# Norms by products with a diagonal of token scales, and a stage's first units with high parts first

**Trace summary.** The page is one execution under the profiler, slowest core; times in us unless marked ns, Lnnn a source line. Parts: engine busy times, 40 slices in busy tenths (PEclk is TensorE's granted clock), DMA queues, the critical chain, the costliest instruction groups (busy, mean ns, idle before and its releaser), DMA issues.

```text
span 1414.2 us, 26104 instructions
## 1 busy us (share of the span) xinstructions
PE 1342.9 (95%) x10471; PEld 1211.0 (86%) x10471; DVE 935.9 (66%) x1362; ACT 742.6 (53%) x1155; POOL 47.2 (3%) x89
## 2 busy tenths in 40 slices
PE   7999988999989889999989999999999998999998
PEld 6878877999978869999968987999987877899997
DVE  7988876777776756777764667555556756555554
ACT  5854226555565655555564635444444654544443
POOL 6000001000000000000000000100001000000000
PEclk9999999999999989999999999999999999999999
DMA  9511038555554127555636544556554550355550
GB/s 275 184 52 33 19 96 284 188 178 178 183 175 149 60 91 264 181 178 180 202 126 201 183 142 159 179 185 195 184 179 149 179 179 1 122 190 195 178 178 31
DMA packets 136844, 222.30 MB, mean 157 GB/s; under 512 B 6281, under 2 KB 107889, under 8 KB 136496
## 3 DMA queue, kind: packets, MB, share of 16 engines
q1 hardware_dynamic: 134464, 214.32, 46.5%
q0 software_dynamic: 2144, 6.61, 1.5%
q10 hardware_dynamic: 144, 0.06, 0.0%
HBM read 219.90 MB, written 1.05 MB: 156 GB/s over the span
## 4 chain that ended last, share of the span: by engine, by line
PE 87%; DVE 7%; ACT 3%; issue 2%; DMA 0%; ACTq 0%; DVEq 0%
PE ps L512 84%; PE ps L838 1%; DVE ulo L498 1%; DVE x_sb L1948 1%; DVE xn_lo L1936 1%; DVE scratch L2377 0%; ACT uhi L490 0%; PE ps L1219 0%; DVE xs L1924 0%; ACT scratch L1447 0%; DMA scratch<-in_mu 0%; DVE x_sb L1954 0%; ACT xn_hi L1478 0%; PE ps L1015 0%; DVE scratch L1981 0%
## 5 line engine op out<-in xcount | busy, mean ns | idle before, releaser
L498 DVE TENSOR_TENSOR ulo<-raw,uhi 128x1024 fp32r<-128x1024 f32 x395 | 482.3, 1225 | 352.9 <-ACT uhi L490 352.3
L490 ACT ACTIVATE uhi<-raw 128x1024 fp32r<-128x1024 f32 x395 | 417.6, 1060 | 418.5 <-PE ps L512 417.6
L512 PE MATMUL ps<-xn_hi,uhi 128*128 128x256 f32 x1472 | 418.2, 284 | 2.2 <-DVE xn_lo L1936 1.7
L512 PE MATMUL ps<-xn_lo,uhi 128*128 128x256 f32 x1472 | 416.7, 283 | 0.0
L512 PE MATMUL ps<-xn_hi,ulo 128*128 128x256 f32 x1472 | 416.6, 283 | 0.0
L512 PEld LDWEIGHTS ps<-xn_hi,uhi 128*128 128x128 f32 x1472 | 282.6, 192 | 5.8 <-issue 1.9
L512 PEld LDWEIGHTS ps<-xn_lo,uhi 128*128 128x128 f32 x1472 | 282.6, 192 | 1.7
L512 PEld LDWEIGHTS ps<-xn_hi,ulo 128*128 128x128 f32 x1472 | 282.5, 192 | 0.0
L512 PE MATMUL ps<-uhi,xm_hi 128*128 128x512 f32 x512 | 200.5, 392 | 2.9 <-DVE xm_lo L2325 1.1
L512 PE MATMUL ps<-ulo,xm_hi 128*128 128x512 f32 x512 | 199.9, 391 | 0.0
L512 PE MATMUL ps<-uhi,xm_lo 128*128 128x512 f32 x512 | 159.1, 389 | 0.0
(11 more groups left out here) (295 smaller groups left out, 1261.3 us busy)
## 6 DMA issues: line engine op xcount, KB each, us to landing
raw<-in_mlp_w SPq DMA_DIRECT2D x64, 1024.0 KB, 5.3
raw<-in_w_up SPq DMA_DIRECT2D x44, 1024.0 KB, 5.1
raw<-in_w_down SPq DMA_DIRECT2D x22, 1024.0 KB, 4.9
raw<-in_gmlp_w_in SPq DMA_DIRECT2D x16, 1024.0 KB, 5.3
raw<-in_fox_w_in SPq DMA_DIRECT2D x16, 1024.0 KB, 5.2
raw<-in_w_rkv SPq DMA_DIRECT2D x12, 1024.0 KB, 6.2
raw<-in_gmlp_w_out SPq DMA_DIRECT2D x8, 1024.0 KB, 4.9
raw<-in_w_q SPq DMA_DIRECT2D x4, 1024.0 KB, 5.3
```

The source lines that it names most:

```text
L490: nc.scalar.activation(ring_unit(uhi, m, n), raw_unit(n, j), ACT.Copy).then_inc(hi_done, 1)
L498: nc.vector.tensor_tensor(ring_unit(ulo, m, n), raw_unit(n, j), ring_unit(uhi, m, n).bitcast(F32), ALU.subtract).then_inc(lo_done, 1)
L512: return nc.tensor.matmul(o, l, r, start=start, stop=stop, skip_group_check=True)
```

**Old kernel.**

| | before |
|---|---|
| median of 3 runs, us | 1416.57 (1416.51 to 1419.28) |
| profiled execution, us | 1415.92, span 1414.2 |
| mean granted TensorE clock | 0.984 |
| TensorE matmul, busy | 1342.9 us (95%), 10471 instructions |
| TensorE weight load, busy | 1211.0 us (86%) |
| VectorE, busy | 935.9 us (66%) |
| ScalarE, busy | 742.6 us (53%) |
| chain of waits, by engine | PE 87%, DVE 7%, ACT 3%, issue 2% |
| chain of waits, transposes of the norms (L838) | 1.1% |

**Task.**

```python
def rms_norm(x, g):
    xf = x.astype(jnp.float32)
    y = xf * lax.rsqrt(jnp.mean(xf * xf, axis=-1, keepdims=True) + RMS_EPS)
    return (y * g.astype(jnp.float32)).astype(x.dtype)

x = x + rms_norm(h, norm_g[l, 1])
h = conv_ffn(rms_norm(x, norm_g[l, 2]), w_up[l], conv_w[l], conv_b[l], w_down[l])
...
h = rms_norm_2(x, mlp_norm_g[i])
x = x + sqrelu_mlp(h, mlp_w1[i], mlp_w2[i])
```

**Change tried.** The norm no longer multiplies the tokens by their scale on VectorE. VectorE writes a 128x128 diagonal of the scales, and TensorE multiplies each block of `x_sb` with that diagonal in fp32, which transposes and scales at once. The first unit of a stage (and, in stages that accumulate by tokens, its first eight or sixteen units) multiplies with the high input first, waiting for high parts only, and then with the low input, waiting for low parts.

```diff
+        def scale_diag(tok):
+            return xs[:, tok, 0:P]
...
+        def u_unit_first(pe, m, o, mhi, mlo, n0, hi_split, lo_split):
+
+            pe.wait_ge(lo_done, m + 1)
+            wh, wl = (b[:, m % RING, :].rearrange("p (k c) -> p k c", c=128) for b in (uhi, ulo))
+            for k in range(NF):
+                pe.wait_ge(hi_split, n0 + k + 1)
+                mm(o, wh[:, k, :], mhi[:, k, :], k == 0, False)
+                mm(o, wl[:, k, :], mhi[:, k, :], False, False)
+            for k in range(NF):
+                pe.wait_ge(lo_split, n0 + k + 1)
+                last = mm(o, wh[:, k, :], mlo[:, k, :], False, k == NF - 1)
+            return last.then_inc(unit_done, 1)
+
+        def d_unit(pe, m, lhi, llo, first, final, i=None, base=0, n0=None):
...
+            if n0 is not None:
+                pe.wait_ge(xhi_done, n0)
             for tok in range(NT):
                 t = slice(P * tok, P * tok + P)
                 for half in range(2):
                     c = slice(512 * half, 512 * half + 512)
                     mm(acc(tok, half, base), lhi[:, t], wh[:, c], first, False)
                     mm(acc(tok, half, base), lhi[:, t], wl[:, c], False, False)
...
+            if n0 is not None:
+                pe.wait_ge(xlo_done, n0)
+                for tok in range(NT):
+                    t = slice(P * tok, P * tok + P)
+                    for half in range(2):
+                        c = slice(512 * half, 512 * half + 512)
+                        last = mm(acc(tok, half, base), llo[:, t], wh[:, c], False, final)
...
-            def norm(n, e):
+            def norm(n):
 
                 for tok in range(NT):
-                    pe.wait_ge(xs_done, 3 * n + tok + 1)
+                    pe.wait_ge(xs_done, NT * n + tok + 1)
                     for b in range(4):
-                        if tok == 1 and b == 2:
-                            pe.wait_ge(xs_done, 3 * n + 3)
                         for f in range(2):
                             c = (2 * b + f) * P
-                            last = nc.tensor.transpose(bank(b, P, T * f + P * tok), xs[:, tok, c:c + P], ident[:, :])
+                            last = mm(bank(b, P, T * f + P * tok), x_sb[:, tok, c:c + P], scale_diag(tok), True, True)
                         if tok == 1:
                             last.then_inc(tr_done, 1)
...
                     step(nc.vector.reciprocal(stat[:, 4 + tok:5 + tok], stat[:, 2 + tok:3 + tok]))
-                    for c in ((slice(0, D),), (slice(0, D // 2), slice(D // 2, D)))[tok]:
-                        TS(xs[:, tok, c], x_sb[:, tok, c], stat[:, 4 + tok:5 + tok], None, ALU.mult).then_inc(xs_done, 1)
+                    TS(scale_diag(tok), ident[:, :], stat[:, 4 + tok:5 + tok], None, ALU.mult).then_inc(xs_done, 1)
```

More of the change, by code:

```diff
@@ L512, in mm, with u_unit @@
             return nc.tensor.matmul(o, l, r, start=start, stop=stop, skip_group_check=True)
-        def u_unit(pe, m, o, mhi, mlo, i=None, first_split=None, split_done=xlo_done):
+        def u_unit(pe, m, o, mhi, mlo, i=None):
             u = 0 if i is None else 12 * i
@@ L518, in u_unit @@
             for k in range(NF):
-                if first_split is not None:
-                    pe.wait_ge(split_done, first_split + k + 1)
                 wh, wl = (b[:, m % RING, 128 * k:128 * k + 128] for b in (uhi, ulo))
@@ L525, in u_unit @@
             return last.then_inc(unit_done, 1)
-        def d_unit(pe, m, lhi, llo, first, final, i=None, base=0):
+        def u_unit_first(pe, m, o, mhi, mlo, n0, hi_split, lo_split):
[10 more added lines that the diff above has]
+        def d_unit(pe, m, lhi, llo, first, final, i=None, base=0, n0=None):
             u = 0 if i is None else 12 * i
@@ L537, in d_unit @@
                     mm(acc(tok, half, base), lhi[:, t], wl[:, c], False, False)
-                for half in range(2):
-                    c = slice(512 * half, 512 * half + 512)
-                    last = mm(acc(tok, half, base), llo[:, t], wh[:, c], False, final)
+                if n0 is None:
+                    for half in range(2):
[5 more added lines that the diff above has]
+                    t = slice(P * tok, P * tok + P)
+                    for half in range(2):
+                        c = slice(512 * half, 512 * half + 512)
+                        last = mm(acc(tok, half, base), llo[:, t], wh[:, c], False, final)
             return last.then_inc(unit_done, 1)
@@ L561, in d_last_pair, with d_gemm @@
                         last.then_inc(tok_ps, 1)
-        def d_gemm(pe, name, lhi, llo, nk=NF, base=0, before=None, by_token=False):
+        def d_gemm(pe, name, lhi, llo, nk=NF, base=0, before=None, by_token=False, n0=None):
             m0 = unit0(at[name])
@@ L567, in d_gemm @@
                     before(k)
-                d_unit(pe, m0 + k, lhi[:, k, :], llo[:, k, :], k == 0, k == nk - 1, base=base)
+                d_unit(pe, m0 + k, lhi[:, k, :], llo[:, k, :], k == 0, k == nk - 1, base=base,
+                       n0=None if n0 is None else n0 + k + 1)
             if by_token:
@@ L827, in gated_transposes, with proj @@
                 last.then_inc(tr_done, 1)
-            def norm(n, e):
+            def norm(n):
                 for tok in range(NT):
-                    pe.wait_ge(xs_done, 3 * n + tok + 1)
+                    pe.wait_ge(xs_done, NT * n + tok + 1)
                     for b in range(4):
-                        if tok == 1 and b == 2:
-                            pe.wait_ge(xs_done, 3 * n + 3)
                         for f in range(2):
                             c = (2 * b + f) * P
-                            last = nc.tensor.transpose(bank(b, P, T * f + P * tok), xs[:, tok, c:c + P], ident[:, :])
+                            last = mm(bank(b, P, T * f + P * tok), x_sb[:, tok, c:c + P], scale_diag(tok), True, True)
                         if tok == 1:
                             last.then_inc(tr_done, 1)
-            def proj(name, q0, mhi, mlo, pairs=4, first_split=None, split_done=xlo_done, between=None,
+            def proj(name, q0, mhi, mlo, pairs=4, n0=None, hi_split=xhi_done, lo_split=xlo_done, between=None,
                      last=None):
@@ L853, in proj @@
                     for j in range(2):
-                        u_unit(pe, m0 + 2 * q + j, bank(4 + (q0 + q) % 4, T, T * j), mhi, mlo,
-                                      first_split=first_split if q == 0 and j == 0 else None,
-                                      split_done=split_done)
+                        o = bank(4 + (q0 + q) % 4, T, T * j)
+                        if n0 is not None and q == 0 and j == 0:
+                            u_unit_first(pe, m0, o, mhi, mlo, n0, hi_split, lo_split)
+                        else:
+                            u_unit(pe, m0 + 2 * q + j, o, mhi, mlo)
             def vectors(groups, b):
@@ L883, in _ @@
             vectors([0], 4)
-            norm(0, 0)
+            norm(0)
             l1a, l2, l1g = (raw[:, n % RAW, :] for n in special[0:3])
@@ L905, in before_last_r @@
                 pe.wait_ge(lora_done, 2)
-            proj("r", 0, xn_hi, xn_lo, first_split=0, split_done=rlo_done, last=before_last_r)
+            proj("r", 0, xn_hi, xn_lo, n0=0, hi_split=rhi_done, lo_split=rlo_done, last=before_last_r)
             pe.wait_ge(landed[special[1] % RAW], landed_at(special[1]))
@@ L1129, in up @@
                         for j in range(2):
-                            u_unit(pe, m + 2 * part + j, bank(4 + 2 * (p % 2) + part, T, T * j),
-                                   xn_hi, xn_lo, i, split if p == 0 and part == 0 and j == 0 else None)
+                            o = bank(4 + 2 * (p % 2) + part, T, T * j)
+                            if p == 0 and part == 0 and j == 0:
+                                u_unit_first(pe, m, o, xn_hi, xn_lo, split, xhi_done, xlo_done)
+                            else:
+                                u_unit(pe, m + 2 * part + j, o, xn_hi, xn_lo, i)
                 def down(q, i=None):
@@ L1156, in conv_ffn @@
                     down(q)
-            norm(1, 2)
+            norm(1)
             conv_ffn(0, 8)
-            norm(2, 3)
+            norm(2)
             m = unit0(at["kvd"])
@@ L1165, in _ @@
                 pe.wait_ge(lo_done, m + e + 1)
-                pe.wait_ge(xlo_done, 8 * 2 + 2 * e + 2)
                 wh, wl = (b[:, (m + e) % RING, :].rearrange("p (k c) -> p k c", c=512) for b in (uhi, ulo))
@@ L1169, in _ @@
                     k = 2 * e + j
+                    pe.wait_ge(xhi_done, 8 * 2 + k + 1)
                     for tok in range(NT):
@@ L1173, in _ @@
                         mm(o, xm_hi[:, k, t], wl[:, j, :], False, False)
-                        last = mm(o, xm_lo[:, k, t], wh[:, j, :], False, k == NF - 1)
+                for j in range(2):
+                    k = 2 * e + j
+                    pe.wait_ge(xlo_done, 8 * 2 + k + 1)
+                    for tok in range(NT):
```

(28 more changed lines are left out.)

**Predicted.** TensorE's products before each norm's first bank were taken to bound: 1.5 us lost in four norms, 0.5 to 1 in three, none in one, 6 to 8 less high-parts gains, so 6 us more: 1422.5 us, range 1414.5 to 1427.5.

**After the run.** Change in run time: +0.49%.

| | before (measured again beside it) | after |
|---|---|---|
| median, us | 1416.42 (18 runs) | 1423.47 (18 runs, 1418.51 to 1427.75) |
| ratio | | 1.0049, 95% interval 1.0039 to 1.0059 |
| profiled execution, us | 1415.92, span 1414.2 | 1422.87, span 1421.1 |
| mean granted TensorE clock | 0.984 | 0.982 |
| TensorE matmul, busy | 1342.9 us, 10471 instructions | 1359.6 us (96%), 10599 instructions |

The change costs 7 us. One of the 18 runs before took 2658.83 us and is left out of the ratio. TensorE has 128 more instructions, one for each of the 8 x 16 blocks: the products are 256 records where the transposes were 128. VectorE is 8.4 us less busy and TensorE 16.7 us more.

The account below looks back on a forecast made before the run.

Parts of the forecast that it names:

- The price of a product: In the norms, an fp32 product is two records, about 0.24 us at full clock, twice a transpose's 0.11 us.
- 0.2 was estimated: In the norm, VectorE's 0.75 us pass over 1024 columns becomes one over 128 columns, estimated at 0.2 us.
- The half clock: Most norms were taken to run at clock 0.50 like the last; ten products 4.6 us, ten transposes 2.3 us.
- 1.75 was forecast: In norms at half clock, the first bank comes 2.3 us later, less a 0.55 us earlier start: 1.75 us later.
- four times 1.5 us was forecast: About 1.5 us lost in each of four norms at the low clock.
- The last norm: Last norm: granted clock 0.50, TensorE waits 2.18 us, a transpose takes 0.23 us; most norms taken to be like it.
- two such norms and the first with 0.5 to 1 us each: Beyond the four low-clock norms, two more and the first lose 0.5 to 1 us each.
- the other side which the prediction named: Denser products keep TensorE at 1.00; first bank 0.55 us earlier in seven norms, 1412.5 us; faster given 0.15.
- High parts first: In the first units, multiplying high parts first gives back about 0.3 us a norm in some norms.

**Why the prediction was right.**

**The main cause.** An fp32 product is two records of TensorE where a transpose is one, and ten of them stand before the first whole bank. With the products alone put in the kernel took 1425.69 us, 9.2 us above before; with a plain transpose in place of each product (the token scales left out), all else as in the change, it took 1411.67 us, 4.9 us below. The prediction had 6 us of loss, and 7 us were measured (1423.47 against 1416.42 us), by this mechanism.

**The price of a product.** The prediction took two records for a product from the attention's rows and 0.24 us at full clock. The trace after the change has 256 records for 128 products, and 32 of them take 3.84 us at a granted clock of 1.00, 0.24 us a product. The Trainium skill says of the transpose mode that it is 4 times faster for FP32 (TensorE: Matmul & The Clock Gate, Terms). This case's traces agree that it is faster and not on the size: 0.24 us a product against 0.11 us of loads for a transpose, both at a clock of 1.00, is a factor of 2.2. The diagonal took 0.29 us where 0.2 was estimated, so TensorE started 0.47 us earlier and not 0.55.

**The half clock.** The prediction read the clock of 0.50 from one norm and took most others for like it. It was so in the four norms in which TensorE had waited 4.5 us (5.0 to 5.3 us before), and there the first bank came 1.76 to 1.78 us later than before, where 1.75 was forecast; their four stretches became 1.54, 4.55, 1.53 and 1.25 us longer. Of the 4.55 us, 1.83 lie between the stream update and the third unit of `kvd`; nearly all of the rest is in the attention itself, whose code is unchanged. With 1.83 us counted there, the four stretches lost 6.15 us, where four times 1.5 us was forecast. What the half clock costs was shown by filling the wait: with sixteen products of the identity ahead of each of these norms the clock was 1.00, ten products took 2.3 us in place of 4.5, the first bank came after 4.27 us in place of 6.4, and the kernel took 1415.96 us, no more than before. The kernel before ran these four norms at 0.50 too, and no run fills its waits; so it is not shown how much of the 7.5 us is the loss undone, and how much a gain that was open to the kernel before as well.

**The last norm was wrong, and favourably.** The prediction named the last norm as one at the half clock and charged two such norms and the first with 0.5 to 1 us each. After the change TensorE waited 1.71 us there in place of 2.18, the clock stayed at 1.00, the first bank came after 4.21 us where it had come after 4.53, and the stretch became 0.56 us shorter (185.95 to 185.39). The norm before the forgetting attention came out even (4.23 to 4.21 us). The term fails because a clock read from one execution was taken as a property of the norm: with the order as the only change, and so with the norm of the kernel before, the first bank of the last norm came after 4.23 us in place of 4.53.

The shorter wait alone does not keep the clock up. With a plain transpose in place of each product TensorE waits 1.71 us ahead of each of the last three norms as well, but it is done with the first token tile in 1.09 us and waits again for the second diagonal. The last norm of that kernel:

```profile
1225.02 1.09 PE L861 MATMUL ps<-ident,x_sb 128*128 128x128 f32 x8 [1.71 <-DVE xs L1956]
1226.65 1.54 PE L861 MATMUL ps<-ident,x_sb 128*128 128x128 f32 x8 [0.54 <-DVE xs L1956]
```

The clock fell in two of the three norms, to 0.71 and 0.83 on average over these stretches:

```profile
873.35:876.10 2.75, 2.18 (x16) 1.74 (x17) 1.58 (x3) 1.67 (x5) 0.00 (x0) 1.00 0.00 0
1058.30:1062.00 3.70, 3.12 (x17) 2.89 (x18) 2.02 (x5) 2.37 (x7) 0.00 (x0) 0.71 0.00 0
1225.00:1228.20 3.20, 2.64 (x18) 2.41 (x18) 1.79 (x4) 2.12 (x6) 0.00 (x0) 0.83 0.00 0
```

With products TensorE works on for 3.84 us without a second wait, and the clock was 1.00 in all nine such norms of the three kernels that have them. That is the other side which the prediction named, denser products that keep TensorE at 1.00: it held in these three norms and not in the four with the longer waits.

**High parts first gave more.** The forecast was about 0.3 us in some norms. Measured was about 2.4 us as the only change (ratio 0.9983, interval 0.9971 to 0.9994), and 2.2 us on top of the products. Part of it can be seen: the first squared-ReLU net became 0.24 us shorter with the order alone, and beside the products the order made both these nets shorter, by 0.25 and 0.23 us, each time with the first bank no earlier. (The second net became 0.28 us shorter with the order alone, but its first bank also came 0.30 us earlier there, so that is no measure of the order.) The largest piece shows in the first stage. With the products alone TensorE waits for low parts in the first unit of `r`, and its granted clock falls after a wait of 1.34 us. The stretch in the kernel with the products alone, then in the full change:

```profile
20.00:30.00 10.00, 8.25 (x51) 7.59 (x49) 10.00 (x19) 4.23 (x6) 5.68 (x12) 0.83 0.97 264
```

```profile
20.00:30.00 10.00, 9.84 (x75) 9.09 (x74) 10.00 (x21) 6.25 (x9) 9.30 (x8) 1.00 0.76 213
```

At the same time into the kernel TensorE is busy 9.84 us with high parts first and 8.25 us without, at clocks of 1.00 and 0.83. The kernel before waits for low parts there too, at most 0.46 us at once; it is busy 9.54 us of this stretch at a clock of 1.00. In the chain of waits the group of 56 records that follows the first stage's projections starts at 60.64 us with the products alone, at 57.88 us in the full change, at 57.83 us before and at 57.30 us with the order alone. That is 2.8 us given back in one stage beside the products, but 0.5 us without them. Where the rest of the 2.4 us lies with the order alone was not settled: the stretches with the attentions spread by more than that.

**The sum came out near for partly other reasons.** The forecast's terms, four of 1.5 us and three of 0.5 to 1 us, add up to 7.5 to 9 us and not to the 6 to 8 that it wrote down. Four norms lost what was forecast. Of the three that ran at the full clock after the change, the nets behind two became no longer (185.44 to 185.37 and 185.95 to 185.39 us), and the attention behind the third spreads too much to say. The first norm was charged with 0.5 to 1 us; by the group of 56 records it cost 2.8 us with the products alone (60.64 against 57.83 us), and nothing was left of that in the full change (57.88). The order gave back about 2 us; and in the profiled execution the part from the third unit of `kvd` through `q` and the attention to the next stream update ran 93.92 us where it had run 91.20, 2.7 us longer, part of it at the half clock. The windows after its last heads, before and after the change:

```profile
498.00:503.00 5.00, 4.97 (x22) 4.16 (x21) 2.27 (x5) 0.00 (x0) 0.00 (x0) 0.66 0.01 3
```

```profile
499.00:504.00 5.00, 5.00 (x21) 4.61 (x20) 2.24 (x5) 0.00 (x0) 0.00 (x0) 0.50 0.00 0
```

The code is the same and TensorE is busy throughout, but at 0.50 in place of 0.66. This part took 91.28 us with the products alone, 92.51 with the order alone, 92.57 with plain transposes and 91.23 with the waits filled. So the 2.7 us do not come with the products; whether the new order has a hand in them, one execution of each kernel does not settle.

**What to carry to other kernels.**

A transpose by a product with a diagonal folds a scaling in for nothing only where TensorE has time to spare: in fp32 it was two records against one, and where TensorE comes out of a wait it may run them at half clock, so count records at the clock of that stretch before moving work from VectorE. Let first units wait only for what is ready first; it was worth 2 us here, by itself or with the products. If TensorE waits some microseconds ahead of short work on the critical path, idle products in that wait can keep the clock up: here they took 7.5 us off the changed kernel.

**What the runs showed of the hardware that was not expected.**

A norm does not have its own clock: the norm before the last net ran at 0.53 before and at 1.00 after the change, with TensorE's wait at 2.18 and 1.71 us. With 2.18 us the first bank of the last three norms came after 3.99, 4.23 and 4.53 us; with 1.71 us and products it came after 4.20 to 4.21 us in all nine such norms of the three kernels with products, at 1.00; with 1.71 us and plain transposes the clock fell in two of three. So the length of the wait does not settle it: what TensorE does behind the wait counts too. The Trainium skill says that the gate knows two ratios, half and full (TensorE: Matmul & The Clock Gate, Part 1, What's actually happening). The stretches above agree, at 0.50 or 1.00 where they lie in one state, and show the values between, such as 0.66, where a stretch holds both.

Waits on low parts cost little in the first stage of the kernel before, where the longest was 0.46 us and the clock stayed at 1.00. With the products alone the longest was 1.34 us, the clock was 0.83 over those 10 us, and the stage's later work came 2.8 us later than in the full change. So a wait's price can be more than its length; this is one execution of each kernel.
